# A two-layer trunk on one core: order of the dense layer's last additions, place of a sum of squares and of a reciprocal, padded rows, final scaling on two engines

## What was changed

Six edits. In the last pair of the dense layer VectorE writes the low half of the hidden tile and adds `down`'s banks ahead of the split of group MIX1 - 1, which now follows behind the loop. The `down` before the last goes hidden block by hidden block (f outside, d inside) and waits for the first hidden pair alone before the first two blocks. In layer 1 the sum of squares of the input projection runs one tile of q later. `ff_hi` and `ff_lo` have rows of 288 elements, 272 of them used. The reciprocal of the pooling counts, which GpSimd's band matrices wait for, stands behind the splits of groups 0 and 1 on VectorE. At the end one idle matmul is left of four; VectorE forms `h_tok * g_final` of the first 128 tokens ahead of the norm's total, ScalarE scales these by the norm, and VectorE scales the other 128 tokens.

```diff
+ROW = 288
-            ff_hi = r2.enter_context(nc.sbuf_tensor("ff_hi", [P, 4, 2, L], F32R))
+            r2.enter_context(nc.sbuf_tensor("space4", [P, 16], F32))
+            ff_hi = r2.enter_context(nc.sbuf_tensor("ff_hi", [P, 4, 2, ROW], F32R))[:, :, :, 0:L]
 ...
@@ sync: stores of the result
-            for t in range(NT):
-                for c in range(2):
-                    sp.wait_ge(out_ready, 2 * t + c + 1)
-                    sp.dma_start(out[t * P:(t + 1) * P, cols], n_tok[:, t, cols]).then_inc(stored, 16)
+            for c in range(2):
+                sp.wait_ge(first_out_ready, c + 1)
+                sp.dma_start(out[0:P, cols], n_tok[:, 0, cols]).then_inc(stored, 16)
+                sp.wait_ge(out_ready, c + 1)
+                sp.dma_start(out[P:2 * P, cols], n_tok[:, 1, cols]).then_inc(stored, 16)
@@ tensor: project(l)
-                if l:
-                    square_sum(2 * l)
 ...
                         m.then_inc(proj_part if c == 0 else weights_done, 1)
-                    if l == 0 and gg == 0:
-                        square_sum(0)
+                        if gg == 0 and c == 1 - l:
+                            square_sum(2 * l)
@@ tensor: down(n, a, g)
+                q = 2 * n + a
+                if q == 2 * STEPS - 2:
+                    for f in range(4):
+                        pe.wait_ge(ff_lo_ready, 2 * n + 1 + f // 2)
+                        for d in range(4):
+                            if f == 0:
+                                pe.wait_ge(down_added, 4 * (q - 1) + d + 1)
+                            slot, c = (2 * n + f // 2) % 4, f % 2
+                            m = split_product(bank[:, 4 + d, 0:L], whi[:, d, f], wlo[:, d, f],
+                                              ff_hi[:, slot, c, :], ff_lo[:, slot, c, :], f == 0, f == 3)
+                            if f == 3:
+                                m.then_inc(down_part if d < 3 else weights_done, 1)
+                    return
                 pe.wait_ge(ff_lo_ready, 2 * n + 2)
-                q = 2 * n + a
@@ tensor: end
-            keep_clock(0, 4)
+            keep_clock(0, 1)
             scatter()
@@ scalar: end
+            act.wait_ge(tok_rstd_ready, 2)
+            act.wait_ge(gained_ready, 2)
+            for c in range(2):
+                act.activation(n_tok[:, 0, cols], (e_silu, e_h)[c][:], ACT.Copy,
+                               scale=rstd2[:, 0:1]).then_inc(first_out_ready, 1)
@@ vector: start
-            dve.wait_ge(consts_built, CONSTS)
-            dve.wait_ge(bands_built, 4)
-            dve.reciprocal(inv_count[:], head_count[:]).then_inc(inv_count_ready, 1)
             dve.wait_ge(gain_loaded, 16)
 ...
             dve.tensor_tensor(w_lo[:, 1, GW // 2:], raw[:, 1, GW // 2:], w_hi[:, 1, GW // 2:].bitcast(F32),
                               ALU.subtract).then_inc(lo_ready, 1)
+            dve.wait_ge(consts_built, CONSTS)
+            dve.wait_ge(bands_built, 4)
+            dve.reciprocal(inv_count[:], head_count[:]).then_inc(inv_count_ready, 1)
             project(0)
@@ vector: dense layer, end of a pair
-                    if n:
+                    if n and pair < 2 * STEPS - 1:
                         split(g + 2 + AHEAD)
                     hidden_rest(pair)
                     if n:
                         add_down(pair - 2, g + 2)
+
+            split(MIX1 - 1)
             split(MIX1)
             add_down(2 * STEPS - 2, MIX1 - 2)
@@ vector: end
+            for c in range(2):
+                dve.wait_ge(scatter_added, NT * c + 1)
+                dve.tensor_tensor((e_silu, e_h)[c][:], h_tok[:, 0, cols], g_final[:, cols],
+                                  ALU.mult).then_inc(gained_ready, 1)
             dve.wait_ge(tok_sum_ready, 2 * NT)
 ...
-            for t in range(NT):
-                for c in range(2):
-                    dve.scalar_tensor_tensor(n_tok[:, t, cols], h_tok[:, t, cols], rstd2[:, t:t + 1],
-                                             g_final[:, cols], ALU.mult, ALU.mult).then_inc(out_ready, 1)
+            for c in range(2):
+                dve.scalar_tensor_tensor(n_tok[:, 1, cols], h_tok[:, 1, cols], rstd2[:, 1:2],
+                                         g_final[:, cols], ALU.mult, ALU.mult).then_inc(out_ready, 1)
```

More of the change, by code:

```diff
@@ L145, in build @@
         with ExitStack() as r2:
-            ff_hi = r2.enter_context(nc.sbuf_tensor("ff_hi", [P, 4, 2, L], F32R))
-            ff_lo = r2.enter_context(nc.sbuf_tensor("ff_lo", [P, 4, 2, L], F32R))
+            r2.enter_context(nc.sbuf_tensor("space4", [P, 16], F32))
+            ff_hi = r2.enter_context(nc.sbuf_tensor("ff_hi", [P, 4, 2, ROW], F32R))[:, :, :, 0:L]
+            ff_lo = r2.enter_context(nc.sbuf_tensor("ff_lo", [P, 4, 2, ROW], F32R))[:, :, :, 0:L]
             ff_silu = r2.enter_context(nc.sbuf_tensor("ff_silu", [P, 2, L], F32))
@@ L283, in build @@
         out_ready = sem("out_ready")
+        first_out_ready = sem("first_out_ready")
+        gained_ready = sem("gained_ready")
         stored = sem("stored")
@@ L408, in _ @@
             sp.dma_start(h_tok[:], acc[0:NT * P, :].rearrange("(t p) m -> p t m", p=P)).then_inc(acc_loaded, 16)
-            for t in range(NT):
-                for c in range(2):
-                    cols = slice(512 * c, 512 * (c + 1))
-                    sp.wait_ge(out_ready, 2 * t + c + 1)
-                    sp.dma_start(out[t * P:(t + 1) * P, cols], n_tok[:, t, cols]).then_inc(stored, 16)
+            for c in range(2):
+                cols = slice(512 * c, 512 * (c + 1))
+                sp.wait_ge(first_out_ready, c + 1)
+                sp.dma_start(out[0:P, cols], n_tok[:, 0, cols]).then_inc(stored, 16)
+                sp.wait_ge(out_ready, c + 1)
+                sp.dma_start(out[P:2 * P, cols], n_tok[:, 1, cols]).then_inc(stored, 16)
             sp.wait_ge(stored, 32 * NT)
```

## What the kernel has to compute

```python
for layer in range(2):
    xn = rmsnorm(h, norm_mix_g[layer])
    q, k, v, u = split(xn @ w_in[layer])
    a = chunk_window_attention(q, k, v, sinks[layer])     # 8 heads, banded, with sinks
    p = multiscale_pool(u, pool_w[layer], pool_scale[layer])  # trailing means / counts
    h = h + concat(a, p) @ w_out[layer]
    xn = rmsnorm(h, norm_ffn_g[layer])
    if layer == 0:
        f = (silu(xn @ w_gate) * (xn @ w_up)) @ w_down    # dense, 3584 hidden
    else:
        f = moe(xn)                                       # top 2 of 8 such experts
    h = h + f
return rmsnorm(h[:, 16:], final_norm_g)
```

## Where the time went without the edit

| what | before |
|---|---|
| median of 3 runs | 1420.92 us |
| profiled execution: own time, span | 1422.45 us, 1420.7 us |
| TensorE busy | 1400.8 us (99%) |
| VectorE busy | 1141.2 us (80%) |
| ScalarE busy | 935.1 us (66%) |
| GpSimd busy | 34.7 us (2%) |
| chain that ended last, shares | TensorE 93%, VectorE 3%, ScalarE 2%, issue 1% |
| granted TensorE clock, mean | 0.999 |
| `w_lo` of 128x512 at 8.77 and 11.21 us (L1472) | 0.69 us each |
| `w_lo` of 128x1024 at 14.64 and 16.77 us | 2.21 us, 1.21 us |
| TensorE's next matmuls issued every | 0.126 us (272 columns) |
| four stores of 256 KB at the end (L413) | issued 1416.20 to 1418.2 us, 2.1 us each to landing |
| DMA rate from 1417 to 1419.8 us | 328 to 405 GB/s |

### Its profile

The page is one execution under the profiler, slowest core; times in us unless marked ns, Lnnn a source line. Parts: engine busy times, 40 slices in busy tenths (PEclk is TensorE's granted clock), DMA queues, the critical chain, the costliest instruction groups (busy, mean ns, idle before and its releaser), DMA issues.

```text
span 1420.7 us, 21185 instructions
## 1 busy us (share of the span) xinstructions
PE 1400.8 (99%) x7850; PEld 1215.1 (86%) x7850; DVE 1141.2 (80%) x992; ACT 935.1 (66%) x813; POOL 34.7 (2%) x56
## 2 busy tenths in 40 slices
PE   8999999999999999999999999999999999999997
PEld 7899999999888888888888888888888888888886
DVE  7776655556767888898898889888889888888987
ACT  5554333335457777777777777777777777777775
POOL 3000000000001000000000000000000000000000
PEclk9999999999999999999999999999999999999999
DMA  9334544454424999999999999999999999999993
GB/s 361 144 121 161 184 169 174 175 178 149 149 90 170 366 379 361 394 362 379 344 361 373 373 392 373 374 335 373 376 364 393 374 343 363 380 377 370 376 372 128
DMA packets 61329, 425.52 MB, mean 300 GB/s; under 512 B 7360, under 2 KB 7360, under 8 KB 10816
## 3 DMA queue, kind: packets, MB, share of 16 engines
q1 hardware_dynamic: 59968, 419.59, 77.3%
q0 software_dynamic: 1280, 4.72, 1.5%
HBM read 418.51 MB, written 5.77 MB: 299 GB/s over the span
## 4 chain that ended last, share of the span: by engine, by line
PE 93%; DVE 3%; ACT 2%; issue 1%; DMA 0%; SPq 0%; DVEq 0%; ACTq 0%
PE bank L517 29%; PE bank L519 29%; PE bank L518 29%; PE bank L913 2%; DVE w_lo L1304 1%; PE bank L844 1%; ACT w_hi L970 1%; PE bank L696 1%; PE bank L679 1%; DMA raw<-w_mix 0%; PE bank L668 0%; DVE xn_lo L1310 0%; PE bank L525 0%; ACT prob L1011 0%; PE bank L786 0%
## 5 line engine op out<-in xcount | busy, mean ns | idle before, releaser
L1304 DVE TENSOR_TENSOR w_lo<-raw,w_hi 128x2048 fp32r<-128x2048 f32 x394 | 896.3, 2289 | 187.6 <-ACT w_hi L970 186.2
L970 ACT ACTIVATE w_hi<-raw 128x2048 fp32r<-128x2048 f32 x394 | 753.6, 1915 | 147.9 <-PE bank L519 147.1
L517 PE MATMUL bank<-w_hi,xg_hi 128*128 128x512 f32 x896 | 354.6, 396 | 1.7 <-DVE w_lo L1304 1.7
L519 PE MATMUL bank<-w_hi,xg_lo 128*128 128x512 f32 x896 | 349.4, 390 | 0.0
L518 PE MATMUL bank<-w_lo,xg_hi 128*128 128x512 f32 x896 | 348.7, 389 | 0.0
L519 PEld LDWEIGHTS bank<-w_hi,xg_lo 128*128 128x128 f32 x896 | 168.2, 188 | 36.1
L517 PEld LDWEIGHTS bank<-w_hi,xg_hi 128*128 128x128 f32 x896 | 168.3, 188 | 35.5 <-DVE w_lo L1304 2.5
L518 PEld LDWEIGHTS bank<-w_lo,xg_hi 128*128 128x128 f32 x896 | 168.5, 188 | 33.3
L517 PE MATMUL bank<-xn_hi,w_hi 128*128 128x272 f32 (+1 forms) x608 | 178.6, 294 | 2.3 <-DVE w_lo L1488 1.1
L517 PE MATMUL bank<-w_hi,ht_hi 128*128 128x512 f32 x448 | 176.3, 394 | 0.0
L519 PE MATMUL bank<-xn_hi,w_lo 128*128 128x272 f32 (+1 forms) x608 | 175.6, 289 | 0.0
(11 more groups left out here) (201 smaller groups left out, 1198.1 us busy)
## 6 DMA issues: line engine op xcount, KB each, us to landing
raw<-w_moe SPq DMA_DIRECT2D x336, 1024.0 KB, 7.3
raw<-w_ffn SPq DMA_DIRECT2D x42, 1024.0 KB, 4.8
raw<-w_mix SPq DMA_DIRECT2D x16, 1024.0 KB, 5.3
h_t<-x_t SPq DMA_DIRECT2D x4, 272.0 KB, 5.6
raw<-w_mix SPq DMA_DIRECT2D x4, 256.0 KB, 6.1
raw<-w_mix SPq DMA_DIRECT2D x2, 512.0 KB, 8.2
acc<-h_tok POOLq DMA_DIRECT2D x1, 1024.0 KB, 11.0
h_tok<-acc SPq DMA_DIRECT2D x1, 1024.0 KB, 8.4
```

The lines of the kernel that those rows point to most:

```text
L517: pe.matmul(o, a_hi, b_hi, start=start, stop=False)
L519: return pe.matmul(o, a_lo, b_hi, start=False, stop=stop)
L970: act.activation(w_hi[:, g % SPLIT, :], raw[:, g % RAW, :], ACT.Copy).then_inc(hi_ready, 1)
L1304: dve.tensor_tensor(w_lo[:, g % SPLIT, :], raw[:, g % RAW, :], w_hi[:, g % SPLIT, :].bitcast(F32), ALU.subtract).then_inc(lo_ready, 1)
```

## A guess before measuring

TensorE issues almost without a gap, so edits gain only by closing its few waits and shortening the last chain. Sum: -1.6 - 1.0 - 0.6 + 1.3 = -1.9, giving 1419.0 us, range 1416.5 to 1420.5.

## Timing with the edit

The kernel needs nearly the same time, 0.16% less.

The changed kernel takes 1419.82 us (median of 15 runs, 1418.4 to 1421.15), beside 1421.16 us for the kernel before in the same runs: a ratio of 0.9984, 95% interval 0.9977 to 0.9991. That is 1.3 us less by the medians, and 2.2 us less by the profiled executions, whose spans are 1418.5 and 1420.7 us. The profiled execution's own time is 1420.22 us.

The account below looks back on a forecast made before the run.

Parts of the forecast that it names:

- within 0.2%: Whole kernel: time within 0.2% of the kernel before, chance 0.64; faster had 0.32, slower 0.04.
- The early splits win 1.3 us by 16.9 us: Start: moving the reciprocal frees VectorE's split from GpSimd's subtraction, where TensorE waited 1.1 us; about -1.3 us by 16.9.
- GpSimd's work then lands beside the additions of the squares and the split of group 2, with 2.3 us of delay, and that split ends about 24.5: Start: GpSimd begins near 17.4, delaying VectorE some 2.3 us; split ends about 24.5 where TensorE used it at 23.3.
- Net +1.3 at the start: Start: the early gain, then VectorE's delay from GpSimd's work, leave the kernel 1.3 us slower there.
- The forecast's other branch: Start: should it keep its gain, the whole kernel would be near 1416.5 us.
- The wait ahead of the last two `down` closes, -1.6, and the sum of squares of layer 1, -1.0: Dense layer's end: early low half and additions remove TensorE's wait, -1.6 us; layer 1: a tile of q covers additions, -1.0.
- the forecast's way to a slower time: Regrouped `down`'s additions come a split late (2.3, less 0.4 slack) and the start loses all 2.3: 1421.9 us.
- The end, -0.6: Kernel's end: fewer idle matmuls and scaling on two engines; the stores' start counts, not their last issue; -0.6 us.
- Padded rows: nothing that the rows show: Padded rows of `ff_hi` and `ff_lo`: no effect that the profile rows show, no term in the sum.
- the three terms that were forecast: Last `down` wait -1.6 us, layer 1's sum of squares -1.0, the end -0.6.

## Afterwards

### Why the prediction was right in its sum, and where its steps missed

The prediction was 1419.0 us (1416.5 to 1420.5), 1.9 less than before, and "within 0.2%"; 1419.82 was measured, 1.3 less by the medians of the same runs and 2.2 by the profiled spans. The main cause of so small a gain is the moved reciprocal: by the profiled spans, what it lets GpSimd do takes back 2.2 us of the 4.4 that the rest of the change wins. With the reciprocal put back alone the kernel took 1416.9 us (by the medians 2.9 less than the changed one), a ratio to before of 0.9962 (0.9948 to 0.9975).

- *The early splits win 1.3 us by 16.9 us.* Right: the first q tile begins 1.5 us earlier than before, and 1.3 earlier than with the reciprocal put back. The splits of 128x512 and 128x1024 fell from 1.67 and 2.21 us to 0.69 and 1.23, since GpSimd no longer subtracts beside them.
- *GpSimd's work then lands beside the additions of the squares and the split of group 2, with 2.3 us of delay, and that split ends about 24.5.* Right in mechanism and size: these operations of VectorE took 1.17 and 0.98 us longer, 2.15 in all, and the split ended at 24.3. With GpSimd's work held until that split was done, both took their time alone (2.53 and 2.29 us) and the kernel 1416.36 us. The Trainium skill, on its page "SBUF — State Buffer", under "Who interferes with whom", says that VectorE and GpSimd share one pair of ports by an exclusive lock. The trace agrees, in that the operation that came second made hardly any progress until the first had ended. VectorE's split began at 21.03 us and ended at 24.30, 2.15 us after GpSimd's last subtraction (22.15), where it takes 2.29 alone; GpSimd's copy began at 17.51 and ended at 19.18, 0.48 us after VectorE's first addition (18.70), where it took 0.61 with GpSimd's work held.
- *Net +1.3 at the start.* Missed in size. TensorE was behind by 1.0 us when it began the third q tile, the first that needs the weights of group 2 (the forecast's own two times, 24.5 and 23.3, give 1.2), but after that wait it ran from 25.7 to 29.1 at a granted clock of 0.50 (1.2 GHz), and was 2.5 us behind at the transposes of v. The prediction priced the wait and not the clock after it. With four idle matmuls in the wait the clock stayed at 1.00, the transposes came 6.16 us after that tile's begin instead of 7.68, and the span was 1416.9 us instead of 1418.5. In another execution, without idle matmuls and with the same 2.2 us of wait, the clock did not fall, so this term is not there every time, and what decides it is open. The forecast's other branch, 1416.5 us if the start keeps its gain, is where the kernel with GpSimd's work held came out (1416.36).
- *The wait ahead of the last two `down` closes, -1.6, and the sum of squares of layer 1, -1.0.* Right: -1.8 from the last up product to the last addition, of which the padded rows make 0.1 (18.02 us with them, 18.12 without), and -1.1 from there to the last eviction of q. These are differences of traces; neither edit was run alone. From 330 to 372 us TensorE was busy all the time, before for 39.77 of these 42 us. The additions of the regrouped `down` came at 344.13, behind both splits and 1.5 us later than reckoned, and TensorE still took up the first of their banks at 345.04 without a wait. Additions that come a split late were the forecast's way to a slower time, and they did not occur.
- *The end, -0.6.* Right: -0.7. Counted from the last expert's rows, the first store was issued 0.74 us earlier, the last 1.4 earlier, and the end moved by 0.7. The DMA moved 381 GB/s from 1415.0 to 1417.6 us, so the stores set the end, as forecast. The scaling on two engines was not run apart from the idle matmuls.
- *Padded rows: nothing that the rows show.* Missed by 0.5 us. The matmuls that read them come every 125.4 ns instead of 126.0, and with rows of 272 alone put back the dense layer took 215.59 us for the stretch that takes 215.01 in each of the four traces with the padding. Nothing in the profile before tells this; why rows 1152 bytes apart give the shorter interval than rows 1088 bytes apart was not tried.

So that the total came out near is in part luck, as misses of opposite sign met. The start cost 2.5 us instead of 1.3, since the clock fell; against that stand 0.5 from the padding, some 0.4 more in the three terms that were forecast (3.6 instead of 3.2), and 0.5 in layer 0's attention and in the experts, whose cause is not shown.

### What to carry to other kernels

Moving an operation off a busy stretch moves also what waits for it: before a reciprocal is taken out of the way, look at what the engine behind it will start, and beside whom. Where GpSimd's work lengthens VectorE's, as here, it belongs beside VectorE work that is not next on TensorE's path; one more wait on GpSimd's side was enough here (1416.36 us, beside 1419.82). A wait of TensorE can cost more than its length: the one of 2.2 us here cost 1.5 us more in the execution in which the clock fell behind it.

### What the runs showed of the hardware that was not expected

- The granted clock fell to 0.50 for 3.4 us, beginning 1.4 us after TensorE had resumed from a wait of 2.2 us. In another trace with a wait of 2.20 us at the same place it stayed at 1.00. Where it fell, the transposes of v began 7.68 us after the 48 products ahead of them, else 6.16.
- Where operations of GpSimd and VectorE met at the start, the one that began second lost. GpSimd's copy of 128x508, begun 0.1 us after VectorE's addition of 128x1088, took 1.67 us, the addition 1.29 as against 1.28 alone. VectorE's addition of 128x272, begun 0.54 us after a subtraction of GpSimd, took 1.31 us instead of 0.44. Beside VectorE's reciprocal and evictions, the copy took 0.61 and a subtraction of 128x512 1.19, beside its additions and split 1.54 and 1.38.
- A moving operand whose rows are 288 elements apart instead of 272 shortened the interval of matmuls of 272 columns by 0.7 to 1.0 ns (means of eleven groups of 48: 6.01 us with padding, 6.05 and 6.06 without).
